# Encoder layer on eight cores: paired projections, norms spread over the steps, first scores ahead of v and u

## What was changed

- For the slots 0 to 6, channels are projected in the bank groups (4, 0), (1, 2), (3,), (5, 6), (7, 8), two to a PSUM bank. q channels 1 and 2 are copied out by one instruction, and so is each pair of u. Slot 7 keeps single channels.
- The squares, the product and the transposes of a tile's norm have tables of steps of their own; transposes come after the softmax transposes in a step. The norms of the feed-forward stage's tiles 0, 1 and 2 move from steps 29 to 35 to steps 24 to 30, and their rows are read back earlier.
- After the q and k projections of slot 0 come the bias and the scores of item 0; the norm transposes of tiles 2 and 3, the v rows and the u projections of slot 0 follow inside step 0.
- The bias table and one-hot are loaded from ScalarE's queue. The load of tile 4 waits for the second half of w_in.
- The last gate and up blocks load at step 31, ahead of w_down, whose three parts are now 6, 8 and 8 chunks; some SBUF tiles change places. A table for early feed-forward work (EARLY, GU_AT) is there, but is empty.

```diff
-    N1_AT = {4 * (t // 2 - 2) + 2 + t % 2: t for t in range(4, 14)}
-    N1_AT.update({21: 14, 22: 15, 23: 16})
+    SQ1_AT, HB1_AT, TR1_AT = {}, {}, {}
+    for t in range(4, 14):
+        n0 = 4 * (t // 2 - 2)
+        SQ1_AT[max(n0 - 1, 0) if t % 2 == 0 else n0 + 2] = t
+        HB1_AT[n0 + 1 + 2 * (t % 2)] = t
+        TR1_AT[n0 + 2 + 2 * (t % 2)] = t
+    SQ1_AT.update({19: 14, 21: 15, 22: 16})
+    HB1_AT.update({20: 14, 22: 15, 23: 16})
+    TR1_AT.update({21: 14, 23: 15, 24: 16})
+    SQ2_AT, HB2_AT, TR2_AT = {24: 0, 26: 1, 28: 2}, {25: 0, 27: 1, 29: 2}, {26: 0, 28: 1, 30: 2}
-    N2_AT = {30: 0, 32: 1, 34: 2}
+    GU_AT = {}
+    EARLY = 0
+    ZG = [((4, 0), (1, 2), (3,), (5, 6), (7, 8)) if s < 7 else tuple((oc,) for oc in (4, 0, 1, 2, 3, 5, 6, 7, 8)) for s in range(8)]
...
-            def proj(s, oc):
+            def proj(s, z):
...
-                for k in range(8):
-                    m = pe.matmul(PF[bank][:, 0:n], wA[:, k, wc:wc + 128], hT[s % 2][:, k, 0:n], start=(k == 0), stop=(k == 7))
+                for j, oc in enumerate(z):
+                    wc = (oc if oc < 5 else oc + 1) * 128
+                    for k in range(8):
+                        m = pe.matmul(PF[bank][:, j * n:(j + 1) * n], wA[:, k, wc:wc + 128], hT[s % 2][:, k, 0:n], start=(k == 0), stop=(k == 7))
...
             norm_transposes("n1", 1, next(ring))
-            for oc in (4, 0, 1, 2, 3):
-                proj(0, oc)
-            norm_transposes("n1", 2, next(ring))
-            norm_transposes("n1", 3, next(ring))
-            v_rows(0)
-            v_rows(1)
-            for oc in (5, 6, 7, 8):
-                proj(0, oc)
+            for z in z_of(0, 4, 1, 3):
+                proj(0, z)
...
                 if n < NITEM:
                     scores(n)
-                if n - 1 in N1_AT:
-                    norm_transposes("n1", N1_AT[n - 1], next(ring))
-                if n - 1 in N2_AT:
-                    norm_transposes("n2", N2_AT[n - 1], next(ring))
+                if n == 0:
+                    norm_transposes("n1", 2, next(ring))
+                    norm_transposes("n1", 3, next(ring))
+                    v_rows(0)
+                    v_rows(1)
+                    for z in z_of(0, 5, 7):
+                        proj(0, z)
...
                 if 1 <= i < 9 and cc == 0:
                     pool_map(i - 1)
+                if n in TR1_AT:
+                    norm_transposes("n1", TR1_AT[n], next(ring))
+                if n in TR2_AT:
+                    norm_transposes("n2", TR2_AT[n], next(ring))
...
             # ScalarE, in a step, after the exponentials
+                if n in HB1_AT:
+                    norm_rows("n1", HB1_AT[n])
+                if n in HB2_AT:
+                    norm_rows("n2", HB2_AT[n])
                 if n in WO_AT and WO_AT[n] < 16:
                     mix_squares(WO_AT[n])
...
-                if n in N1_AT:
-                    norm_rows("n1", N1_AT[n])
-                if n in N2_AT:
-                    norm_rows("n2", N2_AT[n])
-                if n + 1 in N1_AT:
-                    row_squares("n1", N1_AT[n + 1])
-                if n + 1 in N2_AT:
-                    row_squares("n2", N2_AT[n + 1])
+                if n in SQ1_AT:
+                    row_squares("n1", SQ1_AT[n])
+                if n in SQ2_AT:
+                    row_squares("n2", SQ2_AT[n])
...
             # GpSimd
-                if n == 32 + LAG:
+                if n == 31:
                     full_of(("stg", 1, 1))
                     pool.wait_ge(d_dt, N_dt[(7, 1), 3])
+                    load_gate_up(4)
+                if n == 34:
+                    full_of(("S", 31, 1)); full_of(("pl", 7, (3,)))
                     load_down(0)
...
             # SyncE
+            sp.wait_ge(ld_wA[1], 16)
             xn_load(4)
...
-                if t == 22:
+                if t == 20:
                     x1_load(1)
-                if t == 24:
+                if t == 21:
                     x1_load(2)
                 if 0 <= t - 10 <= 16:
                     x1_store(t - 10)
-                if t == 20:
+                if t == 18:
                     x1_load(0)
```

More of the change, by code:

```diff
@@ L203, in build_program @@
     actT = sb("actT", [128, NFC, 384], BF16)
-    hT2 = sb("hT2", [128, 8, 384], BF16)
-    wd_a = sb("wd_a", [128, 10, 1024], BF16)
     wg.append(sb("wg4", [128, 8, 768], BF16))
     wu.append(sb("wu4", [128, 8, 768], BF16))
-    wd_b = sb("wd_b", [128, 4, 1024], BF16)
-    pT = [sb("pT%d" % i, [128, 2, 128], BF16) for i in range(2)]
+    wd_a = sb("wd_a", [128, 6, 1024], BF16)
+    wd_b = sb("wd_b", [128, 8, 1024], BF16)
     pbf = [sb("pbf%d" % i, [128, 256], BF16) for i in range(2)]
-    assert place["at"] <= attn_end
-    place["at"] = attn_end
     wd_c = sb("wd_c", [128, 8, 1024], BF16)
-    wpg = sb("wpg", [128, 8, 1024], BF16)
-    wpe = sb("wpe", [128, 2, 1024], BF16)
     x2b_at = place["at"]
@@ L218, in build_program @@
     x2T = sb("x2T", [128, 8, 128], BF16)
+    assert place["at"] <= tmp_at + 2048
+    hT2 = nc.alloc_sbuf_tensor_at("hT2", [128, 8, 384], BF16, offset=tmp_at + 2048)
+    place["at"] = tmp_at + 8192
+    wpg = sb("wpg", [128, 8, 1024], BF16)
+    wpe = sb("wpe", [128, 2, 1024], BF16)
     sg = sb("sg", [128, 384], F32)
+    pT = [sb("pT%d" % i, [128, 2, 128], BF16) for i in range(2)]
     sig_x2 = nc.alloc_sbuf_tensor_at("sig_x2", [128, 1024], F32, offset=x2b_at)
@@ L274, in has_past, with z_of, z_key @@
         return a >= 2
-    N1_AT = {4 * (t // 2 - 2) + 2 + t % 2: t for t in range(4, 14)}
-    N1_AT.update({21: 14, 22: 15, 23: 16})
+    SQ1_AT, HB1_AT, TR1_AT = {}, {}, {}
[8 more added lines that the diff above has]
+    SQ2_AT, HB2_AT, TR2_AT = {24: 0, 26: 1, 28: 2}, {25: 0, 27: 1, 29: 2}, {26: 0, 28: 1, 30: 2}
     WO_AT = {4 * (t // 2 + 1) + 2 + 2 * (t % 2): t for t in range(16)}
     WO_AT[35 + LAG + 1] = 16
-    N2_AT = {30: 0, 32: 1, 34: 2}
     FP_BANK = {t: (0, 4)[j] if len(g) == 2 else (0, 2, 0)[j] if g[0] == 14 else (0, 2, 4)[j] for g in GROUPS for j, t in enumerate(g)}
+    GU_AT = {}
+    EARLY = 0
+    ZG = [((4, 0), (1, 2), (3,), (5, 6), (7, 8)) if s < 7 else tuple((oc,) for oc in (4, 0, 1, 2, 3, 5, 6, 7, 8)) for s in range(8)]
+    def z_of(s, *ocs):
+        return [z for z in ZG[s] if z[0] in ocs]
+    def z_key(s, oc):
+        return ("z", s, [z for z in ZG[s] if oc in z][0])
     def stat(kind, n):
@@ L291, in build_program @@
     ring = itertools.cycle((3, 4, 5, 6, 7))
-    N_qk = numbered((s, oc, p) for s in range(8) for oc in ((4, 0, 1, 2, 3)) for p in range(2 if s == 7 else 1))
-    N_u = numbered((s, oc, p) for s in range(8) for oc in (5, 6, 7, 8) for p in range(2 if s == 7 else 1))
+    N_qk = numbered((s, oc, p) for s in range(8) for oc in ((4, 0, 1, 3) if s < 7 else (4, 0, 1, 2, 3)) for p in range(2 if s == 7 else 1))
+    N_u = numbered((s, z[0], p) for s in range(8) for z in z_of(s, 5, 6, 7, 8) for p in range(2 if s == 7 else 1))
     N_t0 = numbered(a for a in range(NITEM) if has_past(a))
@@ L369, in proj @@
                 last = 1 if s == 7 else 0
-                done = (a_qk, N_qk[s, oc, last]) if oc < 5 else (d_u, N_u[s, oc, last])
-                for sm, v in P.take(("z", s, oc), bank, done):
+                done = (a_qk, N_qk[s, z[-1] if s == 7 or z != (1, 2) else 1, last]) if z[0] < 5 else (d_u, N_u[s, z[0], last])
+                for sm, v in P.take(("z", s, z), bank, done):
                     pe.wait_ge(sm, v)
@@ L520, in gate_up @@
                 n = GN[g]
-                gbank, ubank = (0, 1) if c % 2 == 0 else (2, 3)
+                if g == 0 and c < EARLY:
+                    gbank, ubank = next(ring), next(ring)
+                else:
+                    gbank, ubank = (0, 1) if c % 2 == 0 else (2, 3)
                 blk = min(c // 4, 4)
@@ L525, in gate_up @@
                     pe.wait_ge(d_hT["n2"], GROUPS[g][-1] + 1)
-                for s, v in P.take(("g", g, c), gbank, (a_sg, act_done(g, c))):
+                for s, v in P.take(("g", g, c), gbank, (d_sg, c + 1) if g == 0 and c < EARLY else (a_sg, act_done(g, c))):
                     pe.wait_ge(s, v)
@@ L550, in down @@
                             pe.wait_ge(d_act, act_done(g, c))
-                            if g == 0 and c in (0, 10, 14):
-                                pe.wait_ge(ld_wd[(0, 10, 14).index(c)], 16)
+                            if g == 0 and c in (0, 6, 14):
+                                pe.wait_ge(ld_wd[(0, 6, 14).index(c)], 16)
                         m = pe.matmul(PF[bank + hf][0:rows, :], actT[:, c, j * 128:j * 128 + rows], wd(c)[:, hf * 512:(hf + 1) * 512],
@@ L630, in tensor @@
                     scores(n)
-                if n - 1 in N1_AT:
-                    norm_transposes("n1", N1_AT[n - 1], next(ring))
-                if n - 1 in N2_AT:
-                    norm_transposes("n2", N2_AT[n - 1], next(ring))
+                if n == 0:
[5 more added lines that the diff above has]
```

(115 more changed lines are left out.)

43 lines of the change are left out of this document (20 added, 23 removed).

## The computation

```python
def _split_proj(x, g_mix_pre, w_in):
    z = _rmsnorm(x, g_mix_pre) @ w_in            # 1024 -> q 512, k 128, v 128, u 512
    return jnp.split(z, [512, 640, 768], axis=-1)

def layer(x):
    q, k, v, u = _split_proj(x, g_mix_pre, w_in)
    a = sliding_window_attention(q, k, v, rel_bias, sinks)   # chunks of 64 rows, 192 keys
    m = multiscale_pool(u) @ w_pool * pool_scale             # trailing means over 2, 4, 8, 16
    x = x + _rmsnorm(concat(a, m) @ w_out, g_mix_post)
    h = _rmsnorm(x, g_ffn_pre)
    f = (silu(h @ w_ffn_gate) * (h @ w_ffn_up)) @ w_ffn_down # 1024 -> 2816 -> 1024
    x = x + _rmsnorm(f, g_ffn_post)
    return x + sigmoid(x @ w_ple_gate) * (p @ w_ple)
```

## Where the time went without the edit

| | before |
|---|---|
| median of 3 runs | 932.4 us (930.89 to 932.85) |
| profiled execution | 932.11 us, span 930.4 us on the slowest core |
| spans of the eight cores | 920.0 to 930.4 us |
| TensorE (PE) busy | 809.7 us, 87% of the span |
| VectorE (DVE) / ScalarE (ACT) / GpSimd (POOL) busy | 356.4 / 324.8 / 201.9 us |
| chain that ended last | PE 72%, issue 6%, DMA 6%, ACT 6%, DVE 5%, POOL 4% |

### One profiled run, no edit

One profiled execution on the slowest core, in us unless ns is written; L12 is line 12 of the kernel. 1 busy time (PEld: TensorE's weight loads), 2 busy tenths in 40 slices (PEclk: granted clock), 3 DMA queues, 4 the chain that ended last, 5 costly groups with the idle time before them and its releaser, 6 DMA issues.

```text
span 930.4 us, 15927 instructions; the slowest of 8 cores (920.0 to 930.4 us)
## 1 busy us (share of the span) xinstructions
PE 809.7 (87%) x5304; PEld 485.0 (52%) x5304; DVE 356.4 (38%) x575; ACT 324.8 (35%) x786; POOL 201.9 (22%) x265
## 2 busy tenths in 40 slices
PE   1778878788864699999999999999999998799984
PEld 1556555555531366545554555555555675467532
DVE  3364777767652232143233332232322331323132
ACT  2156677687562122213230333122311332122121
POOL 2235655454532111200021001200020003000000
PEclk9978999999986699999999999999999999899997
DMA  9957689932234999701120022101120121011001
GB/s 177 228 120 115 132 175 190 186 126 92 69 129 107 190 206 169 148 1 52 49 91 24 4 83 82 47 4 49 62 78 1 52 72 58 0 52 35 1 25 34
DMA packets 38438, 81.72 MB, mean 88 GB/s; under 512 B 3794, under 2 KB 20042, under 8 KB 38361
## 3 DMA queue, kind: packets, MB, share of 16 engines
q0 software_dynamic: 21136, 25.99, 20.1%
q1 hardware_dynamic: 17017, 54.57, 17.8%
q10 hardware_dynamic: 208, 0.16, 0.1%
HBM read 89.03 MB, written 17.66 MB: 115 GB/s over the span
## 4 chain that ended last, share of the span: by engine, by line
PE 72%; issue 6%; DMA 6%; ACT 6%; DVE 5%; POOL 4%; DVEq 0%; ACTq 0%; POOLq 0%; SPq 0%
PE PS L553 17%; PE PS L531 15%; PE PS L538 15%; PE PS L588 7%; PE PS L516 5%; PE PS L378 4%; DMA wA<-w_in 4%; POOL Pn L1210 2%; DMA xn<-sc_x 2%; PE PS L581 2%; ACT Sb L765 1%; PE PS L362 1%; DVE xr L951 1%; ACT hb L709 1%; POOL stats L1169 1%
## 5 line engine op out<-in xcount | busy, mean ns | idle before, releaser
L531 PE MATMUL PS<-hT,wg 128*128 128x384 bf16 (+2 forms) x1056 | 180.9, 315 | 9.6 <-DVE hT L923 5.7
L538 PE MATMUL PS<-hT,wu 128*128 128x384 bf16 (+2 forms) x1056 | 181.1, 315 | 0.5 <-DVE actT L1035 0.4
L1035 DVE TENSOR_TENSOR actT<-PS,sg 128x384 bf16<-128x384 f32 (+2 forms) x132 | 69.1, 523 | 196.7 <-PE PS L538 175.4
L531 PEld LDWEIGHTS PS<-hT,wg 128*128 128x128 bf16 x1056 | 103.1, 98 | 66.6 <-issue 10.7
L538 PEld LDWEIGHTS PS<-hT,wu 128*128 128x128 bf16 x1056 | 103.9, 99 | 56.4 <-issue 1.2
L785 ACT ACTIVATE sg<-PS 128x384 f32<-128x384 f32 (+2 forms) x132 | 61.3, 464 | 172.6 <-PE PS L531 134.1
L378 PE MATMUL PS<-hT,wA 128*128 128x256 bf16 (+1 forms) x576 | 80.2, 296 | 20.1 <-DVE xr L951 15.1
L1166 POOL TENSOR_SCALAR stats<-stats 128x1 f32<-128x1 f32 (+1 forms) x51 | 12.0, 235 | 357.3 <-ACT hb L700 177.4
L553 PE MATMUL PS<-wd_a,actT 128*128 128x512 bf16 (+1 forms) x340 | 79.2, 380 | 0.0
L378 PEld LDWEIGHTS PS<-hT,wA 128*128 128x128 bf16 x576 | 57.8, 105 | 36.3 <-issue 24.9
L1044 DVE SCALAR_TENSOR_TENSOR PS<-PS,stats,gb 128x1024 f32<-128x1024 f32 (+1 forms) x17 | 22.0, 1292 | 134.5 <-POOL stats L1169 134.5
(11 more groups left out here) (148 smaller groups left out, 1002.1 us busy)
## 6 DMA issues: line engine op xcount, KB each, us to landing
xn<-sc_x SPq DMA_DIRECT2D x27, 512.0 KB, 3.7
xn<-x_p SPq DMA_DIRECT2D x16, 512.0 KB, 7.1
xr<-x_p SPq DMA_DIRECT2D x16, 512.0 KB, 4.6
sc_x<-xr SPq DMA_DIRECT2D x16, 512.0 KB, 5.8
y_p<-xn SPq DMA_DIRECT2D x11, 512.0 KB, 2.6
wg<-w_gate POOLq DMA_DIRECT2D x4, 1024.0 KB, 14.3
wu<-w_up POOLq DMA_DIRECT2D x4, 1024.0 KB, 21.0
wA<-w_in POOLq DMA_DIRECT2D x2, 1280.0 KB, 27.9
```

What stands on the lines that cost most here:

```text
L531: m = pe.matmul(PF[gbank][:, 0:n], wg[blk][:, k, cc:cc + 128], hT2[:, k, 0:n], start=(k == 0), stop=(k == 7))
L538: m = pe.matmul(PF[ubank][:, 0:n], wu[blk][:, k, cc:cc + 128], hT2[:, k, 0:n], start=(k == 0), stop=(k == 7))
L1035: dve.tensor_tensor(out=actT[:, c, 0:n], in0=PF[P.bank(uk)][:, 0:n], in1=sg[:, 0:n], op=ALU.mult).then_inc(d_act, 1)
```

## Expected

It took TensorE's idle time, by releaser, in the 41 steps before the feed-forward stage as what counts. About 31 us from waits plus 3 from the start, less 1 for DMA, gave 932.4 - 33 = 899 us, range 884 to 917.

## On the chip

Change in run time: +0.31%.

The changed kernel took 936.42 us, the median of 20 runs, against 932.44 for the kernel before. The ratio is 1.0031, with a 95% interval of 1.0019 to 1.0043. That is about 3 us slower, where 33 us less had been forecast.

What follows compares the result with a forecast made beforehand.

Steps and rivals of the forecast that it cites:

- The first scores ahead of v and u: At the start, scores begun before v and u should hide about 3 us of the first softmax.
- The waits of the steps: TensorE's three waits before the feed-forward stage: together 42 us removed, about 31 us left after new waits and slow last steps.
- the wait for the product: Norm transposes stand 18.9 us for ScalarE's product of the same step; given a later step, they should find it ready.
- that for the residual add before projections: Projections wait 15.1 us for the add freeing their bank; 15 bank uses per slot instead of 19 should remove it.
- New waits: In the steps, with ScalarE and VectorE at 70 to 73%, waits on exponentials and copies take about a quarter back.
- The residual add was expected to drop out with its bank: In the steps, a bank held by w_out is asked for a step later, after the add, ending that wait.
- Reading x back earlier: Read-back at steps 24 to 28 removes a third wait, mostly one of 7.9 us with ScalarE behind a 4.92 us transfer.
- The low clock of the last steps: The last steps keep little TensorE work, so the low clock there (0.61) stays.
- w_out rows: In the last steps they go on costing 6.24 rather than 3.45 us a tile.
- transfers that shorter steps would crowd: DMA share of 0.96 gets tighter with shorter steps, but mostly for weights wanted much later; charged 1 us.
- the feed-forward stage's own time: The feed-forward stage after the 41 steps only starts sooner; no gain or loss inside it is counted.
- The way to a slower time: Held-back tile 4 load and pairs lengthen steps' waits for ScalarE and VectorE; crowded DMA delays rows: near 942 us; slower 0.05.

## Afterwards

### Why the prediction was wrong

**The first scores ahead of v and u were to hide 3 us; they cost 8 to 10. This is the main cause of the measured outcome.** The forecast looked at the softmax that could start earlier, and not at what the scores need: a bias that goes through DRAM, 12.70 + 10.94 us under the weight loads, so that TensorE could begin on it only at 33 to 41 us. TensorE came to it with nothing placed in front, waited 2.5 to 7.5 us on the eight cores of the changed kernel, and had 7 us of work behind the wait (v rows 1.86 us, u projections 4.20 us, two sets of norm transposes). Then it did its own work up to step 4 at a lower granted clock, 0.88 instead of 0.94 with the old order, and that work took 2.6 us longer. With the old order put back in the changed kernel it took 926.36 instead of 936.42 us. The kernel before with the new order alone took 941.7 us, against 933.2 without it in the same rounds. The Trainium skill (DMA: Bandwidth & Descriptors, Rules for kernel authors) asks to issue a transfer early, do other work and wait for it late; both runs agree with that.

**The waits of the steps were to give back about three quarters of 42 us; they gave far less.** Without the start's order the rest of the change is worth 7 us (ratio 0.9923), where about 30 were forecast. The mechanism of each removal was right: the wait for the product fell from 18.9 to 3.8 us, that for the residual add before projections from 15.1 to 2.7, that behind the read-back from 7.9 to nothing. The step that failed was to take listed waits as time, with only a quarter off. Separate banks instead of pairs, with the old start, put 18 us of waits for the residual add back and cost only 3 us of time. In eight middle steps of core 7, 9.8 us of waits for product and residual add went, and 9.0 us of waits for V, PnT and aT came: each removed wait had another condition close behind it.

**New waits were to take a quarter, by being spread over copies and exponentials. They had one clear place, readable in the diff.** The product now stood on ScalarE in front of the v copy of its step, and GpSimd made its rsqrt behind the window sums, so a late rsqrt held V and the attention's output copy. With product and rsqrt moved in the changed kernel (old start order) the time fell from 926.4 to 918.5 us, and steps 4 to 32 from 208.9 to 200.5 us. Moving the product alone gave 919.7 us, and 203.1 us for these steps. The Trainium skill (PSUM — Partial Sum Buffer, Engine vs sequencer instructions) calls the queues of ScalarE, VectorE and GpSimd "strict FIFO"; the trace agrees: on core 7 the product waited 1.63 us for the rsqrt and started at 172.06, and the copy of V, 0.26 us long, started behind it at 173.12.

**The residual add was expected to drop out with its bank.** It only changed doors: it stands in VectorE's queue in front of the copy of the probabilities, and 7.3 us of waits in eight steps were for that copy. With the copy moved ahead, the waits left in eight steps were for ScalarE's copy of the attention's output (6.7 us), and the time stayed at 918.0. TensorE stood 3.8 us less in steps 4 to 20, but was busy 2.2 us longer at a granted clock of 0.92 instead of 0.95. What holds the cadence there, once these places are all mended, and whether shorter waits bring the lower clock, isn't settled.

**Reading x back earlier: right in kind.** The last nine steps took 45.3 instead of 52.4 us. But steps 20 to 32, into which norms of the feed-forward stage moved, took 91.9 instead of 87.5 us, so 2.7 us of the 7.1 remained. That loss is not the price of having the norms there: with them in the same steps, but ScalarE's product behind the v copy and GpSimd's rsqrt ahead of the window sums (old start order), steps 20 to 32 took 86.8 us, at a granted clock of 0.98 instead of 0.95.

**The clock and the DMA share.** The low clock of the last steps stayed (0.73 granted between 290 and 320 us, against 0.61), as forecast, and w_out rows there still took 5.25 us. The forecast charged 1 us for transfers that shorter steps would crowd. In this change one core of eight shows such a wait, VectorE's for rows of x in the last steps (3.7 us). It was too little when the feed-forward stage began at 299.9 us instead of 309.4, in the kernel with all queue places moved: a residual add late for its rows held TensorE 2.1 to 9.8 us, and the stage took 11.0 us longer. The forecast also put the feed-forward stage's own time at no change; it was 2.8 us shorter in the changed kernel, and the cause of that is open.

**The sum.** Forecast -33; measured +3: start order +8 to +10, all the rest -7. Of the 36 us between them, 11 to 13 are the start and about 23 are the waits of the steps: the start turned a small gain into a loss, and the waits taken as time are the larger error. The way to a slower time that was named (a held-back load of tile 4, and pairs that free their bank late) did not occur: with both left in and only the start's order undone, the kernel was 7 us faster than before, and pairs were worth 3 us of gain.

### What to carry to other kernels

Before moving work forward, list everything it needs, transfers above all, and keep ready work in front of the wait: an in-order engine that waits loses all that stands behind. The sum of waits by releaser is no forecast; for each, ask what would have released the instruction next, and in which queue the late operation stands on the other engines. When a gain fails to appear, look for the same late operation under a new name, then move it behind what others wait for. Here ScalarE's product moved by one place was worth some 6 us by the ratios, and the pairing of all banks some 3.

### What the runs showed that was not expected

- A small bias table that goes to DRAM and back took 12.70 us out (8 KB) and 10.94 us in (72 KB in the last of three loads), beside the loads of w_in. In these first 60 us size hardly mattered: loads of 512 KB on the same queue had medians of 13.0 and 20.9 us to landing in the kernel before, while over the whole kernel the repeated ones had 2.6 to 7.1 us.
- Kernels in which TensorE stood less also had the lower granted clock, so part of what the waits gave was lost. In the window from 100 to 260 us every core of the kernel before had a granted clock of 0.99 to 1.00; in the changed kernel five of eight had 0.96 to 0.98. With the copy ahead of the residual add core 0 had 0.95 and TensorE was busy for 137.45 of 160 us, against 131.91 before. On core 0 of the changed kernel TensorE had stood 1.69 and 0.93 us within three microseconds, and of the four w_out groups that follow two took 1.91 us instead of 1.03. It is no simple rule: with ScalarE's product moved alone, six of eight cores had 1.00. What decides this wasn't tried.
